# One of eight projection pieces of a head divided in two halves, the second half behind the transposes of the values

## The chip, the cores and the metric

The kernel runs on one core of a Trainium2 chip. That core has TensorE (PE in the profile, with its weight loads apart as PEld), VectorE (DVE), ScalarE (ACT), GpSimd (POOL) and SyncE (SP, which issues most DMAs). Each engine works through its own list of instructions in order, and the engines meet at semaphores. The metric is the device time of one execution in microseconds (us); lower is better.

## The reference, cut to what matters

Four layers run one after the other: two attention layers of a first block, then a gated DeltaNet layer, then a latent attention layer. The change is in the third, the DeltaNet layer. With 16 meta tokens ahead of 512 tokens it computes, for eight heads of width 128:

```
h = rms_norm(x)
z = h @ w_in                                     # q, k, v and gate of every head
q, k, v = silu(causal_dwconv(z[..., :3 * 1024]))
lower  = tril_strict((k * beta) @ k.T * decay)   # per head and chunk of 128 tokens
system = lower + identity
u_base, w_dec = solve(system, [v * beta, k * beta * exp(gc)])
attn   = tril(q @ k.T * decay)
for each chunk:                                  # in order, with a state of 128 x 128
    u = u_base - w_dec @ state
    o = (q * exp(gc)) @ state + attn @ u
    state = state * exp(gc_last) + k_dec.T @ u
out = x + (rms_norm(o) * silu(gate)) @ w_out
```

## The kernel before, in words

Everything of this layer is in class DeltaMixer, with DeltaPrepare ahead of it. No scheduler decides the order: each engine's list is written out by hand, with the same two loops in `tensor`, `scalar`, `vector` and `gpsimd`. The outer loop runs over eleven **turns**, i = -2 to 8, the inner one over twelve **slots**, g = 0 to 11. In a turn up to four heads are at work in different stages:

- `hp` = i + 2 is projected: eight pieces x = 0 to 7 (q, k, v and gate, each in two halves of 264 tokens). A piece is `project(hp, x)` on TensorE: eight contraction steps of 128, which sum into one bank of PSUM, number 4. There is one such bank for all pieces, so piece x + 1 may begin only when ScalarE's `copy_piece` (L2580, d_zp) has taken piece x out; project waits for that on `zc`. Table PIECE says which slot has which piece: piece 4, the first half of the values, is in slot 7, piece 5 in slot 9.
- From the copied pieces VectorE computes the causal convolution `conv` (L2715 and L2718, d_ct), ScalarE its `tanh` (L2591, d_th), VectorE then `silu`, ScalarE the `squares` (L2598, d_sq). ScalarE's tanh of the keys is in slot 7, behind copy_piece of piece 4.
- `hf` = i + 1 gets its key and query products, decays and transposes; `values_T` (L2388 with d_cv) is in slot 8.
- `hs` = i has its triangular system inverted in six levels of two slots. In an even slot TensorE makes `level_products` (L2422), which need VectorE's two subtractions of the level before (L2834, first into d_X and then into d_XT); ScalarE's `copy_level` (L2622, d_BX) takes them out. In the odd slot `inverse_products` (L2433 and L2438) need that copy.
- `hc` = i - 1 goes through the scan over its chunks.

So turn -2 has only a projection, turn -1 a projection and hf, turn 0 these and hs, turns 1 to 5 all four; from turn 6 on nothing is projected. In turn -2 the gate decays are prepared too: `scalar_decays` (L2227 to L2229) on ScalarE, then `vector_decays` (L2211 to L2221) on VectorE, which stands ahead of the last half of the keys' convolution there.

The lines that matter for the order:

```
PIECE = {1: 0, 3: 1, 4: 2, 5: 3, 7: 4, 9: 5, 10: 6, 11: 7}
...
if g in self.PIECE:
    copy_piece(hp, self.PIECE[g])
...
    if hp == 0 and self.PIECE[g] == 4:
        self.prepare.scalar_decays(act)
if g in (5, 7, 11):
    tanh(hp, (5, 7, 11).index(g))
if g in (8, 9):
    squares(hp, g - 8)
```

Of the kernel before, what the change touches and what calls it, by code (L numbers as in the profile page):

```python
# [21 lines left out]
KD = D // P  # L22
# [1895 lines left out]
def chunk_cols(t):  # L1918

    return slice(0, N_META) if t == 0 else slice(N_META + (t - 1) * P, N_META + t * P)  # L1920


def chunk_len(t):
    return N_META if t == 0 else P
# [317 lines left out]
class DeltaMixer:  # L2242
# [4 lines left out]

    SLOTS = 2 * (LEVELS - 1)
    PIECE = {1: 0, 3: 1, 4: 2, 5: 3, 7: 4, 9: 5, 10: 6, 11: 7}
    SCAN = {0: ("o", 0), 1: ("w", 1), 2: ("o", 1), 3: ("w", 2), 4: ("o", 2), 5: ("w", 3), 6: ("o", 3), 7: ("w", 4),  # L2250
            8: ("o", 4)}
    GATED_T = {3: 0, 5: 1, 7: 2, 9: 3, 10: 4}
# [71 lines left out]
    def tensor(self, pe):  # L2324
        nc, s = self.nc, self.s
        ps = s.ps

        def project(h, x):
            i, half = divmod(x, 2)
            if x == 0:  # L2330
                pe.wait_ge(self.w_in[h % 2], 64 * (h // 2 + 1))
            if 8 * h + x:
                before = 8 * h + x - 1
                h0, x0 = divmod(before, 8)
                if x0 < 6:
                    pe.wait_ge(self.zc, 6 * h0 + x0 + 1)
                else:
                    pe.wait_ge(self.gz, 2 * h0 + x0 - 5)
            n = TOK // 2
            for b in range(KD):  # L2340
                ins = nc.tensor.matmul(ps[:, 4, 0:n], s.w[h % 2][:, b, i, :], s.uT[:, b, half * n:(half + 1) * n],  # L2341
                                       start=(b == 0), stop=(b == KD - 1))
            ins.then_inc(self.z, 1)


        def sums(h):
# [148 lines left out]
        def gated_T(h, t):  # L2495
            n, j = chunk_len(t), CH * h + t
            pe.wait_ge(self.y, j + 1)
            pe.wait_ge(self.oc, CH * h + min(t + 2, CH))
            if t == 4:
                pe.wait_ge(self.fin, j)  # L2500
            nc.tensor.transpose(ps[:, 7, 3 * P:3 * P + n], s.y[0:n, t % 2, :], s.ident[0:n, 0:n]).then_inc(self.yT, 1)
# [37 lines left out]
        for i in self.turns():  # L2539
            hs, hf, hp, hc = self.heads(i)  # L2540
            for g in range(self.SLOTS):
                if hs is not None:
                    (inverse_products if g % 2 else level_products)(hs, self.level(g))
                if hc is not None:
                    if g in self.GATED_T:
                        gated_T(hc, self.GATED_T[g])
                    if g in self.SCAN:
                        scan(hc, *self.SCAN[g])
                    if hc == NH - 1:
                        for j in range(2 * g, min(2 * g + 2, len(self.begun))):  # L2550
                            begin_rest(j)
                if hf is not None and g in fold:
                    fold[g](hf)
                if hp is not None and g in self.PIECE:
                    project(hp, self.PIECE[g])
                    if hp == 0 and self.PIECE[g] == 0:
                        self.prepare.gates_T(pe)
                    if hp == 0 and self.PIECE[g] == 3:
                        self.prepare.gate_sums(pe)
                q = self.part_at(i, g)  # L2560
                if q is not None:
                    out_products(q, *self.parts[q])
            if hs is not None:
                solved_products(hs)
# [4 lines left out]
    def scalar(self, act):  # L2569
        nc, s = self.nc, self.s  # L2570
        ps = s.ps
        half = TOK // 2

        def copy_piece(h, x):
            i, part = divmod(x, 2)
            act.wait_ge(self.z, 8 * h + x + 1)
            if i < 3:
                if h:
                    act.wait_ge(self.cn, 12 * (h - 1) + 4 * (i + 1))
                nc.scalar.copy(s.zp[:, i, 3 + part * half:3 + (part + 1) * half], ps[:, 4, 0:half]).then_inc(self.zc, 1)  # L2580
            else:
                if h:
                    act.wait_ge(self.gz, 2 * (h - 1) + part + 1)
                nc.scalar.activation(s.thg[:, part * half:(part + 1) * half], ps[:, 4, 0:half], ACT.Tanh, scale=0.5
                                     ).then_inc(self.gt, 1)

        def tanh(h, i):
            act.wait_ge(self.cn, 12 * h + 4 * (i + 1))
            if 3 * h + i:
                act.wait_ge(self.si, 3 * h + i)  # L2590
            nc.scalar.activation(s.th[:, :], s.ct[:, (3 * h + i) % 2, :], ACT.Tanh, scale=0.5).then_inc(self.ct, 1)  # L2591

        def squares(h, r):
            act.wait_ge(self.si, 3 * h + r + 1)
            if h:
                act.wait_ge(self.sm, h)
            x = s.cq[:, h % 4, :] if r == 0 else s.ck[:, h % 2, :]
            nc.scalar.activation(s.sq[:, r, :], x, ACT.Square, scale=0.5).then_inc(self.sq, 1)  # L2598

        def decays(h):  # L2600
            act.wait_ge(self.gr, h + 1)
            if h:
                act.wait_ge(self.at, h)
            for t in range(CH):
                n = chunk_len(t)
                ins = nc.scalar.activation(s.dm[0:n, chunk_cols(t)], self.place_of(t), ACT.Exp, bias=s.sm[0:n, NGC, h, t:t + 1])
            ins.then_inc(self.dm, 1)

        def copy_first(h):
            act.wait_ge(self.x1T, h + 1)  # L2610
            if h >= 2:
                act.wait_ge(self.bx, 6 * (h - 1))
            nc.scalar.copy(s.X[0:N_META, h % 2, self.first], self.place_of(0))
            nc.scalar.copy(s.X[:, h % 2, self.main], ps[:, 5, :]).then_inc(self.x1c, 1)

        def copy_level(h, l):
            act.wait_ge(self.bx, 6 * h + l - 1)
            if 6 * h + l > 2:
                act.wait_ge(self.xt, 6 * h + l - 2)
            if self.chunks(l)[0] == 0:  # L2620
                nc.scalar.copy(s.BX[0:N_META, self.first], ps[0:N_META, 3, 0:N_META])
            nc.scalar.copy(s.BX[:, self.main], ps[:, 0, :]).then_inc(self.bc, 1)  # L2622

        def copy_wT(h):
            act.wait_ge(self.wd, h + 1)
            if h:
                act.wait_ge(self.ws, LT * h)
            nc.scalar.copy(s.wdT[:, :], ps[:, 1, :]).then_inc(self.wdc, 1)

        def out_squares(h, t):  # L2630
            n, j = chunk_len(t), CH * h + t
            act.wait_ge(self.oc, j + 1)
            if j:
                act.wait_ge(self.os, j)
            if j >= 2:
                act.wait_ge(self.cs, j - 1)
            nc.scalar.activation(s.dump[0:n], s.o[0:n, t % 2, :], ACT.Square, scale=s.fac[0:n, h % 4, FS_ROW, t:t + 1],
                                 accum_out=s.tiny[0:n, 64 + j % 2:65 + j % 2]).then_inc(self.os, 1)

        for i in self.turns():  # L2640
            hs, hf, hp, hc = self.heads(i)
            for g in range(self.SLOTS):
                if hs is not None and g % 2 == 0:
                    copy_level(hs, self.level(g))
                if hc is not None and g in self.SCAN and self.SCAN[g][0] == "o":
                    out_squares(hc, self.SCAN[g][1])
                if hf is not None:
                    if g == 1:
                        decays(hf)
                    if g == 10:  # L2650
                        copy_first(hf)
                if hp is not None:
                    if g in self.PIECE:
                        copy_piece(hp, self.PIECE[g])
                        if hp == 0 and self.PIECE[g] == 2:
                            self.prepare.scalar_gates(act)
                        if hp == 0 and self.PIECE[g] == 4:
                            self.prepare.scalar_decays(act)
                    if g in (5, 7, 11):
                        tanh(hp, (5, 7, 11).index(g))  # L2660
                    if g in (8, 9):
                        squares(hp, g - 8)
            if hs is not None:
                copy_wT(hs)
# [4 lines left out]
    def gpsimd(self, pool):  # L2669
# [21 lines left out]
        for i in self.turns():  # L2691
            hs, hf, hp, hc = self.heads(i)
            for g in range(self.SLOTS):
                if hc is not None and g in self.SCAN and self.SCAN[g][0] == "o":
                    out_rstd(hc, self.SCAN[g][1])
                if hf is not None and g == 0:
# [1255 lines left out]
```

## Time and profile before

| what | value |
|---|---|
| median of 3 runs | 3099.66 us (3099.51 to 3099.98) |
| the profiled execution | 3097.91 us, of which the span is 3096.0 us |
| TensorE busy, share of the span | 2985.6 us, 96% |
| VectorE busy | 1515.0 us, 49% |
| ScalarE busy | 805.2 us, 26% |
| mean granted TensorE clock | 0.986 |

The span runs from the first to the last instruction. Shares are means over four layers with different limits; what a change in one layer is worth is read from that layer's own waits. The eleven turns begin at 2162 us of the span and the last projection piece ends before 2613 us.

### The profile page before, as it was taken

The page shows a single profiled execution, that of the slowest core. Times are in us where ns is not written, and L with a number is a line of the kernel's source. Part 1 is how long each engine was busy: PE and PEld are TensorE (multiplying, and loading weights), DVE is VectorE, ACT ScalarE, POOL GpSimd, SP SyncE. Part 2 cuts the span into 40 slices and gives each one's busy share as a digit, 9 for nine tenths or more (in the row PEclk, how much of TensorE's full clock was granted, in tenths as well). Part 3 has the DMA queues.
Part 4 walks back from the last instruction along what each step waited for, and adds up shares of the span by engine and source line. Part 5 has one row for each costly group of instructions (what it writes and reads, how often), then busy time and mean ns, then how long its engine had stood idle before and what let it go on. Part 6 is the DMA issues. An engine that isn't in the chain of part 4 may idle for free. (4 is left out here: it accounts for less than half of the span.)

```text
span 3096.0 us, 36926 instructions
## 1 busy us (share of the span) xinstructions
PE 2985.6 (96%) x14067; PEld 1912.0 (62%) x14067; DVE 1515.0 (49%) x3451; ACT 805.2 (26%) x2029; POOL 446.5 (14%) x745
## 2 busy tenths in 40 slices
PE   5999999999999999799999999997999999999999
PEld 2445555555555554688787878654788888644444
DVE  2344544645645433656666565443455656443441
ACT  1113323323323321213323233221222222121230
POOL 1221221321312000111202011000001111011100
PEclk8999999999999999899999999998999999999999
DMA  7330001000102200411111212305211110030101
GB/s 246 136 136 28 28 28 55 28 28 28 55 28 89 75 1 34 146 57 55 53 57 55 76 35 85 134 1 142 71 34 28 28 55 28 1 112 28 55 1 55
DMA packets 137432, 186.65 MB, mean 60 GB/s; under 512 B 22285, under 2 KB 90541, under 8 KB 135205
## 3 DMA queue, kind: packets, MB, share of 16 engines
q1 hardware_dynamic: 136056, 184.21, 18.7%
q8 instruction: 113, 1.85, 0.3%
q14 instruction: 63, 0.51, 0.1%
q10 hardware_dynamic: 1200, 0.09, 0.0%
HBM read 174.61 MB, written 9.67 MB: 60 GB/s over the span
## 5 line engine op out<-in xcount | busy, mean ns | idle before, releaser
L488 PE MATMUL a_psP<-a_w,a_uT 128*128 128x512 f32 x1536 | 700.0, 600 | 5.6 <-DMA a_w<-a_w_in 5.6
L488 PEld LDWEIGHTS a_psP<-a_w,a_uT 128*128 128x128 f32 x1536 | 280.4, 192 | 323.0 <-issue 323.0
L737 DVE TENSOR_REDUCE a_small<-a_psS 128x1 f32<-128x768 f32 (+1 forms) x192 | 140.8, 775 | 401.7 <-PE a_psS L516 401.7
L1460 PE MATMUL b_psP<-b_w,b_uT 128*128 128x256 f32 x768 | 183.8, 382 | 1.1 <-DVE b_raw L1743 0.5
L643 ACT ACTIVATE a_e<-a_psS,a_small 128x768 f32<-128x768 f32 (+1 forms) x192 | 144.0, 754 | 139.0 <-DVE a_small L737 138.6
L1460 PEld LDWEIGHTS b_psP<-b_w,b_uT 128*128 128x128 f32 x768 | 141.7, 190 | 23.9 <-issue 3.9
L1780 DVE TENSOR_REDUCE b_small<-b_psS 128x2 f32<-128x512 f32 x64 | 44.3, 692 | 213.2 <-PE b_psS L1517 213.2
L650 ACT COPY a_pT<-a_psS 128x768 f32<-128x768 f32 (+1 forms) x96 | 63.1, 657 | 311.2 <-PE a_psS L525 311.2
L538 PEld LDWEIGHTS a_psO<-a_v,a_pT 128*128 128x128 f32 x896 | 115.1, 192 | 45.9 <-issue 45.9
L1617 ACT ACTIVATE b_e<-b_psS,b_small 128x512 f32<-128x512 f32 x128 | 86.8, 683 | 192.0 <-DVE b_small L1793 190.1
L1624 ACT COPY b_e<-b_psS 128x512 f32<-128x512 f32 x128 | 71.9, 587 | 228.7 <-PE b_psS L1527 147.5
L1460 PE MATMUL b_psP<-b_wt,b_us 128*128 128x256 f32 x512 | 122.4, 386 | 3.9 <-DVE b_wt L1690 3.9
L2341 PE MATMUL d_ps<-d_uT,f_place 128*128 128x264 f32 x512 | 120.4, 388 | 3.2 <-ACT d_zp L2580 1.9
L2341 PE MATMUL d_ps<-d_uT,d_w 128*128 128x264 f32 x512 | 121.5, 391 | 1.6 <-DVE d_yT L2736 0.9
L516 PE MATMUL a_psS<-a_kT,a_qT 64*128 64x256 f32 (+1 forms) x640 | 122.4, 492 | 0.0
L538 PE MATMUL a_psO<-a_v,a_pT 128*128 128x128 f32 x896 | 115.5, 275 | 0.0
L713 POOL TENSOR_TENSOR a_small<-a_small,a_eps_sum 128x1 f32<-128x1 f32 x96 | 18.4, 192 | 650.1 <-ACT a_dump L654 650.1
L1460 PEld LDWEIGHTS b_psP<-b_wt,b_us 128*128 128x128 f32 x512 | 96.0, 192 | 22.2 <-issue 6.6
L2341 PEld LDWEIGHTS d_ps<-d_uT,f_place 128*128 128x128 f32 x512 | 94.8, 190 | 21.0 <-ACT d_zp L2580 4.0
L2341 PEld LDWEIGHTS d_ps<-d_uT,d_w 128*128 128x128 f32 x512 | 95.9, 192 | 18.4 <-DVE d_yT L2736 2.1
L654 ACT ACTIVATE a_dump<-a_psO,a_small 128x128 f32<-128x128 f32 x96 | 35.3, 368 | 203.4 <-PE a_psO L538 203.4
L800 DVE TENSOR_TENSOR a_work<-a_work 128x256 f32<-128x256 f32 x96 | 86.4, 939 | 0.4
(475 smaller groups left out, 5243.6 us busy)
## 6 DMA issues: line engine op xcount, KB each, us to landing
a_w<-a_w_in SPq DMA_DIRECT2D x16, 2048.0 KB, 8.5
b_w<-b_w_in SPq DMA_DIRECT2D x48, 512.0 KB, 3.9
a_yT<-mod_w SPq DMA_DIRECT2D x8, 1536.0 KB, 8.4
a_yT<-mod_w SPq DMA_DIRECT2D x8, 1024.0 KB, 18.7
b_yT<-b_w_in SPq DMA_DIRECT2D x16, 512.0 KB, 3.8
f_place<-bias_table SPq DMA_DIRECT2D x64, 128.0 KB
f_place<-a_w_in SPq DMA_DIRECT2D x16, 512.0 KB, 6.3
d_w<-a_w_in SPq DMA_DIRECT2D x16, 512.0 KB, 6.6
```

Source lines behind the costliest of these rows:

```text
L488: ins = nc.tensor.matmul(s.psP[:, x % 2, :], s.uT[:, a, t * P:(t + 1) * P], w[:, a, :], start=(a == 0), stop=(a == KD - 1))
L516: ins = nc.tensor.matmul(self.score_banks(k, keys)[:, a:b], s.qT[rows, h, t * P:(t + 1) * P], s.kT[rows, g % 2, h, keys.start + a:keys.sta ...
L538: ins = nc.tensor.matmul(s.psO[:, 0:P], s.pT[:, k * P:(k + 1) * P], s.v[:, g % 2, keys.start // P + k, h * P:(h + 1) * P], start=(k == 0), ...
L643: nc.scalar.activation(s.e[:, k, 0:n], self.score_banks(k, keys), ACT.Exp, bias=self.nm[i % 2][:, k:k + 1], accum_out=self.r[i % 4][:, k:k ...
L650: nc.scalar.copy(s.pT[:, 0:n], self.score_banks(0, keys)).then_inc(self.wTr, 1)
L737: nc.vector.tensor_reduce(self.nm[i % 2][:, k:k + 1], self.score_banks(k, keys), AX_X, ALU.max, negate=True).then_inc(self.mx, 1)
L800: nc.vector.tensor_tensor(r5[:, :, :, half, :], x5[:, :, :, 1 - half, :], sin, ALU.mult).then_inc(self.sined, 1)
L1460: ins = nc.tensor.matmul(out, lhsT, rhs, start=(a == 0), stop=(a == 3))
L1617: nc.scalar.activation(s.e[:, k, :].rearrange("p (b r c) -> p r b c", b=8, c=8), s.psS[:, k, :].rearrange("p (r b c) -> p r b c", b=8, c=8 ...
L1624: nc.scalar.copy(s.e[:, k, :], s.psS[:, k, :]).then_inc(self.wTr, 1)
L1780: nc.vector.tensor_reduce(self.m_ctx, ctx, mybir.AxisListType.XY, ALU.max).then_inc(self.cm, 1)
L2341: ins = nc.tensor.matmul(ps[:, 4, 0:n], s.w[h % 2][:, b, i, :], s.uT[:, b, half * n:(half + 1) * n], start=(b == 0), stop=(b == KD - 1))
```

## The change

In slot 7 TensorE issues only the first four contraction steps of piece 4. The other four are issued in slot 8, behind the level products, the scan and the transposes of the values. Only the last step raises the semaphore for ScalarE, so ScalarE's copy of piece 4 is moved to slot 8 as well, behind copy_level and out_squares and ahead of squares. The decays of turn -2, which were tied to that copy, stay in slot 7. Tables of the other engines are not touched.

```
+    SPLIT = 7
...
-        def project(h, x):
+        def project(h, x, b0=0, b1=KD):
...
-            if 8 * h + x:
+            if b0 == 0 and 8 * h + x:
...
-            for b in range(KD):
+            for b in range(b0, b1):
...
-            ins.then_inc(self.z, 1)
+            if b1 == KD:
+                ins.then_inc(self.z, 1)
...
-                if hp is not None and g in self.PIECE:
+                if hp is not None and g == self.SPLIT:
+                    project(hp, self.PIECE[g], 0, KD // 2)
+                elif hp is not None and g == self.SPLIT + 1:
+                    project(hp, self.PIECE[g - 1], KD // 2, KD)
+                elif hp is not None and g in self.PIECE:
...
-                    if g in self.PIECE:
+                    if g == self.SPLIT + 1:
+                        copy_piece(hp, self.PIECE[g - 1])
+                    elif g in self.PIECE and g != self.SPLIT:
                         copy_piece(hp, self.PIECE[g])
                         if hp == 0 and self.PIECE[g] == 2:
                             self.prepare.scalar_gates(act)
-                        if hp == 0 and self.PIECE[g] == 4:
-                            self.prepare.scalar_decays(act)
+                    if hp == 0 and g == self.SPLIT:
+                        self.prepare.scalar_decays(act)
```

Line numbers of the changed kernel are one to eight higher. TensorE's rows of turn 1, slots 7 to 9, before (L2341 is a piece, L2422 the level products, L2489 and L2492 the scan, L2388 the transposes of the values, L2433 and L2438 the inverse products):

```order
L2341 MATMUL d_ps<-d_uT,d_w 128x264 x8
L2422 MATMUL d_ps<-d_X,d_BT 128x128 x4
L2489 MATMUL d_ps<-d_state,d_cq 128x128
L2492 MATMUL d_ps<-d_u,d_attT 128x128
L2388 MATMUL d_ps<-f_identity,d_cv 16x128
L2388 MATMUL d_ps<-f_identity,d_cv 128x128 x4
L2433 MATMUL d_ps<-d_BX,d_XT 128x128 x4
L2438 MATMUL d_ps<-d_XT,d_BX 128x128 x4
```

The same place of the changed kernel:

```order
L2342 MATMUL d_ps<-d_uT,d_w 128x264 x4
L2424 MATMUL d_ps<-d_X,d_BT 128x128 x4
L2491 MATMUL d_ps<-d_state,d_cq 128x128
L2494 MATMUL d_ps<-d_u,d_attT 128x128
L2390 MATMUL d_ps<-f_identity,d_cv 16x128
L2390 MATMUL d_ps<-f_identity,d_cv 128x128 x4
L2342 MATMUL d_ps<-d_uT,d_w 128x264 x4
L2435 MATMUL d_ps<-d_BX,d_XT 128x128 x4
L2440 MATMUL d_ps<-d_XT,d_BX 128x128 x4
```

Four of the eight steps moved from ahead of the level products to behind the transposes; nothing else moved on TensorE.

ScalarE's rows of turn -2, from the copy of piece 3 to the copy of piece 5, before (d_zp is a copied piece, d_small the decays, d_th a tanh, d_sq a square):

```order
L2580 COPY d_zp<-d_ps 128x264 [waits op_mod_b_in]
L2227 ACTIVATE d_small<-d_small 128x40 [waits op_mod_cols]
L2228 ACTIVATE d_small<-d_small 128x40
L2229 ACTIVATE d_small<-d_ps 128x40
L2591 ACTIVATE d_th<-d_ct 128x528 [waits op_h_in2,op_h_in0]
L2598 ACTIVATE d_sq<-d_cq 128x528 [waits op_h_in2]
L2580 COPY d_zp<-d_ps 128x264 [waits op_mod_b_in]
```

The same place of the changed kernel:

```order
L2227 ACTIVATE d_small<-d_small 128x40 [waits op_mod_cols]
L2228 ACTIVATE d_small<-d_small 128x40
L2229 ACTIVATE d_small<-d_ps 128x40
L2597 ACTIVATE d_th<-d_ct 128x528 [waits op_h_in2,op_h_in0]
L2586 COPY d_zp<-d_ps 128x264 [waits op_mod_b_in]
L2604 ACTIVATE d_sq<-d_cq 128x528 [waits op_h_in2]
L2586 COPY d_zp<-d_ps 128x264 [waits op_mod_b_in]
```

The copy of piece 4, first of these rows before, now stands behind the three decays and the tanh of the keys.

ScalarE's rows of turn -1, from the first tanh on, before and then changed:

```order
L2591 ACTIVATE d_th<-d_ct 128x528 [waits op_h_in2,op_h_in0]
L2580 COPY d_zp<-d_ps 128x264 [waits op_h_in0,op_mod_b_in]
L2591 ACTIVATE d_th<-d_ct 128x528 [waits op_h_in2,op_h_in0]
```

```order
L2597 ACTIVATE d_th<-d_ct 128x528 [waits op_h_in2,op_h_in0] x2
L2586 COPY d_zp<-d_ps 128x264 [waits op_h_in0,op_mod_b_in]
L2604 ACTIVATE d_sq<-d_cq 128x528 [waits op_mod_w_in0,op_h_in2]
```

Here too the copy of piece 4 changed places with the tanh of the keys; in turns 0 to 5 it also comes behind copy_level.

## Rows read from the trace of the kernel before

**Rows 1.** The page, part 1: engine, busy us (share of the span), instructions.

```profile
PE 2985.6 (96%) x14067; PEld 1912.0 (62%) x14067; DVE 1515.0 (49%) x3451; ACT 805.2 (26%) x2029; POOL 446.5 (14%) x745
```

**Rows 2.** Waits of TensorE, 2160 to 2740 us: us in total, times, longest.

```profile
PE d_ps L2433 <- ACT d_BX L2622: 4.0, 7, 0.7
```

**Rows 3.** Timeline of TensorE, turn 1, slots 7 to 9: start us, us, instruction, [idle before].

```profile
2334.29 3.73 PE L2341 MATMUL d_ps<-d_uT,d_w 128*128 128x264 f32 x16
2337.86 1.05 PE L2422 MATMUL d_ps<-d_X,d_BT 128*128 128x128 f32 x8
...
2340.62 0.60 PE L2433 MATMUL d_ps<-d_BX,d_XT 128*128 128x128 f32 x3 [0.72 <-ACT d_BX L2622]
```

**Rows 4.** Timeline of ScalarE in the same stretch.

```profile
2339.45 0.65 ACT L2591 ACTIVATE d_th<-d_ct 128x528 f32<-128x528 f32 x1 [1.02 <-DVE d_ct L2718]
2340.00 0.57 ACT L2622 COPY d_BX<-d_ps 128x512 f32<-128x512 f32 x1
```

**Rows 5.** Timeline of VectorE in the same stretch.

```profile
2336.55 0.68 DVE L2834 TENSOR_TENSOR d_XT<-d_XT,d_ps 128x512 f32<-128x512 f32 x1
```

**Rows 6.** Timelines of VectorE and TensorE in turn 6, where level products wait.

```profile
2632.72 0.67 DVE L2834 TENSOR_TENSOR d_XT<-d_XT,d_ps 128x512 f32<-128x512 f32 x1
2633.53 1.13 PE L2422 MATMUL d_ps<-d_X,d_BT 128*128 128x128 f32 x8 [0.61 <-DVE d_XT L2834]
```

**Rows 7.** Timelines of VectorE and TensorE in turn 0, slots 7 to 9.

```profile
2275.08 0.68 DVE L2834 TENSOR_TENSOR d_XT<-d_XT,d_ps 128x512 f32<-128x512 f32 x1
2276.69 1.05 PE L2422 MATMUL d_ps<-d_X,d_BT 128*128 128x128 f32 x8
...
2278.45 0.71 PE L2433 MATMUL d_ps<-d_BX,d_XT 128*128 128x128 f32 x4 [0.16 <-ACT d_BX L2622]
```

**Rows 8.** Timelines of VectorE, ScalarE and TensorE in turn -2, around piece 4's copy.

```profile
2182.36 0.20 DVE L2213 TENSOR_TENSOR d_small<-d_ps,d_small 128x40 f32<-128x40 f32 x1
...
2183.09 0.38 ACT L2580 COPY d_zp<-d_ps 128x264 f32<-128x264 f32 x1 [1.96 <-PE d_ps L2341]
2183.37 0.24 ACT L2227 ACTIVATE d_small<-d_small 128x40 f32<-128x40 f32 x1
...
2186.03 0.64 ACT L2591 ACTIVATE d_th<-d_ct 128x528 f32<-128x528 f32 x1 [2.21 <-DVE d_ct L2718]
...
2183.53 3.83 PE L2341 MATMUL d_ps<-d_uT,f_place 128*128 128x264 f32 x16 [0.47 <-ACT d_zp L2580]
```

**Rows 9.** Timelines of ScalarE and TensorE in turn -1, around piece 4's copy.

```profile
2224.04 0.38 ACT L2580 COPY d_zp<-d_ps 128x264 f32<-128x264 f32 x1 [3.37 <-PE d_ps L2341]
2225.17 0.64 ACT L2591 ACTIVATE d_th<-d_ct 128x528 f32<-128x528 f32 x1 [0.75 <-DVE d_ct L2718]
2225.72 0.63 ACT L2598 ACTIVATE d_sq<-d_cq 128x528 f32<-128x528 f32 x1
...
2224.47 2.27 PE L2341 MATMUL d_ps<-d_uT,d_w 128*128 128x264 f32 x9
```

**Rows 10.** Stretches: us, busy us (instructions) of PE, PEld, DVE, ACT, POOL, clock, DMA.

```profile
1262.40:1265.50 3.10, 0.06 (x1) 0.00 (x0) 2.96 (x3) 2.84 (x5) 1.93 (x2) 0.91 1.03 403
1265.50:1268.40 2.90, 2.88 (x7) 2.33 (x8) 1.61 (x3) 1.63 (x4) 2.74 (x6) 0.50 0.62 186
1195.80:1202.00 6.20, 3.59 (x10) 1.72 (x10) 1.64 (x3) 0.72 (x3) 0.94 (x3) 1.00 0.00 0
2298.20:2360.50 62.30, 61.53 (x410) 53.82 (x409) 36.78 (x98) 14.24 (x40) 8.86 (x16) 1.00 0.14 35
2364.10:2367.40 3.30, 3.30 (x20) 2.98 (x19) 2.30 (x11) 0.00 (x0) 1.01 (x1) 0.50 0.35 86
```

**Rows 11.** Timeline of TensorE: the sums of squares, slot 0 of turns 1, 2, 3.

```profile
2298.18 1.07 PE L2356 MATMUL d_ps<-d_masks,d_sq 128*16 128x1 f32 x9
...
2360.56 0.63 PE L2356 MATMUL d_ps<-d_masks,d_sq 128*16 128x1 f32 x5
...
2424.48 0.74 PE L2356 MATMUL d_ps<-d_masks,d_sq 128*16 128x1 f32 x6
```

## The prediction

> **What bounds the kernel now.** The page's busy shares come first: TensorE is busy for 96% of the span, VectorE for 49%, ScalarE for 26% [rows 1]. The time is TensorE's list of matmuls plus its gaps. So the next view is who TensorE waits for in the DeltaNet layer, and there one line bears on the place that is edited: the inverse products (L2433) wait seven times for ScalarE's copy_level (d_BX, L2622), 4.0 us in total and 0.7 at most [rows 2]. Six of these waits stand in slot 9 of turns 0 to 5, behind the transposes of the values: 0.16 us in turn 0 [rows 7], 0.72 or 0.73 in each of turns 1 to 5 [rows 3]. Together that is 3.8 us, and this is all that moving work into these gaps could save.
>
> The timelines of turn 1 show why the gap is there. TensorE ends piece 4, makes the level products, one step of the scan and the transposes, and is done at 2340.62 - 0.72 = 2339.90 [rows 3]. ScalarE can't yet have copied the level products: it works in order, and ahead of copy_level stands the tanh of the keys, which waits for VectorE's convolution until 2339.45. Copy_level then runs from 2340.00 to 2340.57 [rows 4]. The reader is to see that the gap ends by VectorE's and ScalarE's lists, not by anything that TensorE does between 2334 and 2340.
>
> **The change in turns 1 to 5.** No matmul is added or removed: sixteen rows of 128x264 take 2337.86 - 2334.29 = 3.57 us [rows 3], so half a piece is 1.78 us. It leaves its place ahead of the level products and comes behind the transposes. What was its first place hiding? The level products need VectorE's subtraction into d_XT of the level before. This begins at 2336.55 [rows 5]. Where level products wait for it, in turn 6, they start 2633.53 - 2632.72 = 0.81 us behind its start [rows 6]. So they can't start before 2337.36. Now they start at 2337.86, half a microsecond later, and nothing is seen to wait; with the half piece gone TensorE comes to them at 2334.29 + 1.78 = 2336.07 and waits 1.29 us. VectorE is not made earlier by that.
>
> From the level products' start to the transposes' end is 2339.90 - 2337.86 = 2.04 us [rows 3]. The second half then ends at 2337.36 + 2.04 + 1.78 = 2341.18, where the inverse products now start at 2340.62: 0.56 us later. This counts the transposes to the end of their record (0.71 us for five, of which the next matmul can overlap some 0.17 if the flow goes on), so the lower bound is 0.4. I take 0.5. The old gap is filled, a larger one opens in front of the level products, and for five turns the sum is +2.5 us (2.0 to 2.8). Copy_level still ends at 2340.57, ahead of the new start, and costs nothing. Piece 4's copy by ScalarE now comes behind copy_level and out_squares; it is taken while TensorE makes the inverse products (1.9 us), and piece 5 needs it only behind those, so it costs nothing; without that cover it would cost its 0.4 us.
>
> **Turn 0.** The same sum: d_XT's subtraction at 2275.08, level products from 2275.89 instead of 2276.69, 2278.45 - 0.16 - 2276.69 = 1.60 us to the transposes' end, half a piece: 2279.27 against 2278.45 [rows 7]. That is 0.82, with the overlap 0.65; I take +0.7.
>
> **Turns -2 and -1.** Here the edit to ScalarE's list decides. There is only one PSUM bank for pieces, so piece 5 waits for the copy of piece 4, and that copy now stands behind the tanh of the keys, which waits for VectorE's whole key convolution. In turns -2 and -1 TensorE has nearly nothing else to do.
>
> In turn -2 the copy began at 2183.09, and piece 5 0.44 us later [rows 8]. Now ScalarE does the decays first. These need VectorE's row at 2182.36, which ends at 2182.56; they begin then at about 2182.62 and not at 2183.37, 0.75 earlier, and so does all that hangs on them (VectorE's decays, the rest of the convolution, tanh): tanh at 2186.03 - 0.75 = 2185.28 [rows 8]. ScalarE begins its next instruction 2225.72 - 2225.17 = 0.55 behind a tanh [rows 9], so the copy begins at 2185.83: 2.74 us later than before. If the decays don't begin earlier, it is 3.49. I take +2.7. Behind it every piece of turn -2 waits for the copy or the gate of the one before, so nothing is caught up.
>
> In turn -1 the copy began at 2224.04 and piece 5 at 2224.47; tanh ran from 2225.17, and the next instruction began at 2225.72, where the copy now stands [rows 9]: +1.7 us. VectorE's list ahead of that tanh is unchanged, and the second half of piece 4 ends at about the time that it did, since the transposes only change places with it. I see no bound far from this.
>
> **The clock.** The new gap of turn -2 is 2.7 + 0.5 = 3.2 us without a matmul. The nearest row is the gap before 1265.5: 3.1 us with 0.06 busy, and behind it the granted clock is 0.50, the lower level of 1.2 GHz, for about three microseconds. A gap of 2.2 us at 1195.8 has 1.00 behind it, and the 62.3 us that hold turn 1's gap of 0.72 have 1.00 throughout [rows 10]. So turn -2 is likely to get such a drop and turn -1, with 1.7 us, is not. Its price stands in the distance of the sums of squares: 2424.48 - 2360.56 = 63.92 us with a stretch at 0.50 [rows 10], 2360.56 - 2298.18 = 62.38 without [rows 11], so 1.5 us. Drops stand behind the sums of squares in some turns too; with all later work shifted, one of them may come or go.
>
> Sum: 2.5 + 0.7 + 2.7 + 1.7 = 7.6, with the drop 9.1 us. The profiled execution's 3097.91 us would become 3107.0. The median of the runs shown is 1.75 us above it, about one drop of the clock; I add the same 9.1 to the median: 3108.8 us.
>
> **The rivals.**
>
> 1. No drop in turn -2, or an old one goes: +7.6 or, with both, +6.1, so 3107.3 or 3105.8. For it: only some low stretches in these rows are followed by a drop. Against it: the nearest gap is. 22%.
> 2. Two drops more, the second behind turn -1's gap: +10.6, so 3110.3. The gap of 2.2 us without one speaks against it. 14%.
> 3. Not slower: the gaps of slot 9 are filled. This needs d_XT's subtraction to begin by 2336.07 - 0.81 = 2335.26, 1.3 us before its row [rows 5]; below that point each turn gives back its 0.72, 3.8 us in all, against 4.4 of turns -2 and -1: +0.6 without a drop, 3100.3, which can't be told from no change (0.2% is 6.2 us, about what a measurement can tell). VectorE's list holds nothing that would start earlier. 5%.
> 4. Faster by over 0.2% would need more than all gaps of slot 9 and two clock drops fewer. 2%.
> 5. The clock drops in each of turns 0 to 5, behind the new gap of 1.3 us before the level products: six times 1.5 on top, +18, so 3118. The 0.7 us gaps leave the clock at 1.00 [rows 10]. The Trainium skill (TensorE: Matmul & The Clock Gate, section "A second HAM failure mode: psum-queue depth-cycling") says that frequent short idling between groups of matmuls can make the clock swing; by that rule the sum would be this rival's, and the trace of before, with such gaps in every turn and no drop behind them, does not agree. 3%.
>
> My forecast has what is left, 54%.
>
> **How the numbers follow.** The forecast's own range is 8.1 to 10.5 us (turn -2 at 2.7 or 3.5, the other terms at their bounds). The range to 8 in 10 has to take in rivals 1 and 2: from 3105.4 to 3111.0. Slower by over 0.2% means over 3105.9: the forecast, rivals 2 and 5 and two thirds of rival 1 give 0.54 + 0.14 + 0.03 + 0.08 = 0.79, rounded to 0.8. Within 0.2%: rival 3, the rest of rival 1 and some error in the terms, 0.18. Faster: 0.02.
>
> **What would show each step.** In the profile after, TensorE should wait for ScalarE's d_zp by 3.2 us in turn -2 and 1.7 in turn -1 at the start of piece 5; in turns 0 to 5 the waits for d_BX should be gone, and level products should wait some 0.9 to 1.3 us for d_XT (L2834's line moved by eight). The clock should read 0.50 for some three microseconds behind the first of these gaps. From the start of turn 1's sums to turn 2's, both at full clock, it should be 62.9 us and not 62.4. The prediction is wrong if the level products don't wait, if piece 5 of turn -2 begins less than 2 us later, or if more than one clock drop comes or goes.

## The result and the profile after

The changed kernel takes 3108.03 us (median of 7 runs, 3106.96 to 3109.94), the kernel before, run beside it, 3099.51 (7 runs, 3095.65 to 3099.98). The ratio is 1.0029 with a 95% interval of 1.0019 to 1.0039: slower by 8.5 us in the medians, some 9 by the ratio.

The page, the line that answers to [rows 1]:

```profile
PE 2989.9 (96%) x14067; PEld 1915.7 (62%) x14067; DVE 1514.6 (49%) x3451; ACT 804.4 (26%) x2029; POOL 445.2 (14%) x745
```

TensorE has the same 14067 matmuls and is busy 4.3 us longer; the span grew by 11.3 us in this pair of profiled executions (3107.3 against 3096.0). So most of the loss is waiting, and some of it matmuls that ran slower. Which waits, TensorE's list of the DeltaNet layer says (us in total, times, longest), the view of [rows 2]:

```profile
PE d_ps L2424 <- DVE d_XT L2842: 9.3, 10, 1.1
PE d_ps L2342 <- ACT d_zp L2586: 6.6, 6, 3.2
PE d_ps L2342 <- DVE d_yT L2744: 1.9, 2, 0.9
...
PE d_ps L2435 <- ACT d_BX L2628: 0.2, 1, 0.2
```

The waits for d_BX in front of the inverse products (L2435 now, 4.0 us before) are all but gone, as the change would have it. In their place the level products wait ten times for d_XT, and pieces wait up to 3.2 us for a copy. Before, these two lines were:

```profile
PE d_ps L2422 <- DVE d_XT L2834: 2.8, 4, 1.1
PE d_ps L2341 <- ACT d_zp L2580: 2.3, 5, 0.5
```

So four of the ten waits for d_XT, 2.8 us, were there before; they are those of turn 6.

Turns -2 and -1, the rows that answer to [rows 8, 9]; timelines of ScalarE and TensorE:

```profile
2182.83 0.24 ACT L2227 ACTIVATE d_small<-d_small 128x40 f32<-128x40 f32 x1 [1.46 <-DVE d_small L2213]
...
2185.49 0.64 ACT L2597 ACTIVATE d_th<-d_ct 128x528 f32<-128x528 f32 x1 [2.20 <-DVE d_ct L2726]
2186.03 0.36 ACT L2586 COPY d_zp<-d_ps 128x264 f32<-128x264 f32 x1
...
2186.45 5.52 PE L2342 MATMUL d_ps<-d_uT,f_place 128*128 128x264 f32 x16 [3.15 <-ACT d_zp L2586]
...
2229.76 0.64 ACT L2597 ACTIVATE d_th<-d_ct 128x528 f32<-128x528 f32 x1 [4.50 <-DVE d_ct L2726]
2230.31 0.36 ACT L2586 COPY d_zp<-d_ps 128x264 f32<-128x264 f32 x1
...
2230.72 3.61 PE L2342 MATMUL d_ps<-d_uT,d_w 128*128 128x264 f32 x15 [1.57 <-ACT d_zp L2586]
```

Read them from the bottom of each of the two groups (a contraction step is two rows of the profile, so a whole piece is x16, half of one x8): piece 5 waits for the copy, the copy stands right behind the tanh of the keys, and the tanh waits for VectorE's convolution. TensorE's own rows show the second effect: in turn -2 the sixteen rows of piece 5 took 5.52 us where they took 3.83 before. The clock of the stretches around them (columns as in [rows 10]):

```profile
2183.40:2186.30 2.90, 0.00 (x0) 0.00 (x0) 2.11 (x9) 0.81 (x3) 0.00 (x0) 1.00 0.00 0
2186.60:2189.70 3.10, 3.10 (x9) 2.42 (x10) 0.27 (x1) 0.34 (x1) 0.00 (x0) 0.58 0.01 3
2229.20:2230.70 1.50, 0.00 (x0) 0.00 (x0) 1.50 (x4) 0.94 (x3) 0.00 (x0) 1.00 0.00 0
2230.80:2234.00 3.20, 3.20 (x15) 2.75 (x16) 0.39 (x1) 0.41 (x1) 0.00 (x0) 1.00 0.00 0
```

Behind the gap of 3.15 us the granted clock is down (0.58 is a mean of the two levels, mostly the lower), behind the one of 1.57 it is not.

Turn 1, which answers to [rows 3]; timeline of TensorE:

```profile
2344.16 1.95 PE L2342 MATMUL d_ps<-d_uT,d_w 128*128 128x264 f32 x8
2347.24 1.13 PE L2424 MATMUL d_ps<-d_X,d_BT 128*128 128x128 f32 x8 [1.13 <-DVE d_XT L2842]
...
2349.20 1.95 PE L2342 MATMUL d_ps<-d_uT,d_w 128*128 128x264 f32 x8
2350.98 0.72 PE L2435 MATMUL d_ps<-d_BX,d_XT 128*128 128x128 f32 x5
```

From the start of piece 4 to the inverse products it is 2350.98 - 2344.16 = 6.82 us; before it was 2340.62 - 2334.29 = 6.33. The gap behind the transposes is closed and one of 1.13 us has opened ahead of the level products.

### The profile page after: what moved, and what is told of

The parts are those of the page before. It is cut to its first block and busy times, and to the rows that moved or that the text cites. A ratio compares the mean times of both kernels' runs of the same rounds, so it can differ in the third digit from the quotient of the medians.

```text
span 3107.3 us, 36926 instructions
## 1 busy us (share of the span) xinstructions
PE 2989.9 (96%) x14067; PEld 1915.7 (62%) x14067; DVE 1514.6 (49%) x3451; ACT 804.4 (26%) x2029; POOL 445.2 (14%) x745
```

## The experiments

All are against the kernel before on the same chip. A median of the kernel before was 3098.73 us beside the first four, 3098.95 beside the next four and 3099.02 beside the last two.

**1. The split in turns 0 to 5 alone.**

```
-                if hp is not None and g == self.SPLIT:
+                if hp is not None and hp >= 2 and g == self.SPLIT:
...
-                    if g == self.SPLIT + 1:
+                    if hp >= 2 and g == self.SPLIT + 1:
```

> The changed kernel with the split, and the later copy of piece 4, only for heads 2 to 7, so in turns 0 to 5; turns -2 and -1 as before the change. Theory A (two separate losses: in turns -2 and -1 ScalarE's copy behind the tanh of the keys, in turns 0 to 5 the wait for d_XT that the half piece had covered): the waits for d_zp of 3.2 and 1.6 us are gone, the waits of 0.8 and 1.1 us for d_XT stay; +0.7 + 5 x 0.5 = about +3 us against the kernel before, plus or minus one drop of the clock (1.5). Theory B (all of the loss comes from the first two turns and the clock drop behind them): within 1 us of the kernel before. Theory C (a divided piece costs in itself, the same in each of eight turns): 6/8 of +8.5, about +6 us.

Measured 3102.15 us, +3.4; ratio 1.0010 (1.0001 to 1.0019). TensorE's waits:

```profile
PE d_ps L2424 <- DVE d_XT L2842: 9.3, 10, 1.1
PE d_ps L2342 <- ACT d_zp L2586: 2.3, 5, 0.5
```

The waits for d_XT are the changed kernel's, those for d_zp are the old ones again. That is theory A's size. B, no loss in turns 0 to 5, doesn't fit the waits, and its 1 us lies only near the lower edge of the interval (1.0001 is 0.3 us); C's +6 lies at the edge of the interval (1.0019 is 5.9 us), and the next run decides on it.

**2. Only ScalarE's later copy, for all heads; piece 4 whole in slot 7.**

```
-                if hp is not None and g == self.SPLIT:
-                    project(hp, self.PIECE[g], 0, KD // 2)
-                elif hp is not None and g == self.SPLIT + 1:
-                    project(hp, self.PIECE[g - 1], KD // 2, KD)
-                elif hp is not None and g in self.PIECE:
+                if hp is not None and g in self.PIECE:
```

> Only ScalarE's part of the change: piece 4 is issued whole in slot 7 as before, but its copy stands in slot 8 as in the changed kernel, for all heads. Theory A: the waits for d_zp in turns -2 and -1 are as in the changed kernel (3.2 and 1.6 us) and the clock drops behind the first; in turns 0 to 5 the wait for d_BX of 0.7 us is back and none for d_XT: +4.4, with the drop +5.9 us against the kernel before. Theory C (the divided matmuls cost): near 0. Theory D (the later copy costs in every turn): over +8.

Measured 3107.44 us, +8.7; ratio 1.0025 (1.0015 to 1.0034). No matmul is divided here and the loss is nearly all there, so theory C falls. The waits:

```profile
PE d_ps L2342 <- ACT d_zp L2582: 6.6, 6, 3.2
PE d_ps L2435 <- ACT d_BX L2624: 4.0, 7, 0.7
PE d_ps L2424 <- DVE d_XT L2838: 2.8, 4, 1.1
```

They are as theory A has them, with the old 4.0 us for d_BX, but the median is 2.8 us above its +5.9, and so it meets the number of theory D (the later copy costs in every turn, over +8). The turns speak against D: from the sums of squares of one turn to those of the next, at full clock, it is 62.40 us in this run (2303.05 to 2365.45), as before (62.38). The last two experiments ask where the 2.8 us are from.

**3. Seven of the eight steps stay, turns 0 to 5.**

```
-                    project(hp, self.PIECE[g], 0, KD // 2)
+                    project(hp, self.PIECE[g], 0, KD - 1)
...
-                    project(hp, self.PIECE[g - 1], KD // 2, KD)
+                    project(hp, self.PIECE[g - 1], KD - 1, KD)
```

(on top of the first experiment's edit)

> As the first of these kernels (heads 2 to 7 only), but seven of the eight contraction steps stay in slot 7 and one is moved. One step is 0.45 us, less than the 0.5 us by which the level products came later than d_XT allowed. Theory A: the level products come as early as d_XT allows and hardly wait; the inverse products start when they did, since ScalarE's copy of the level products is no earlier; the wait for d_BX shrinks from 0.7 to about 0.3 us, because the moved step lies in it, and the rest stands ahead of the level products; time as before, within 1 us, plus or minus one drop of the clock. Theory C: about +6 us.

Measured 3098.15 us; ratio 1.0000 (0.9991 to 1.0009). The time is as expected: a divided piece costs nothing in itself as long as what is moved fits into the slack ahead of d_XT. The wait was not as expected:

```profile
2342.06 1.09 PE L2424 MATMUL d_ps<-d_X,d_BT 128*128 128x128 f32 x8
...
2343.98 0.61 PE L2342 MATMUL d_ps<-d_uT,d_w 128*128 128x264 f32 x2
2345.28 1.16 PE L2435 MATMUL d_ps<-d_BX,d_XT 128*128 128x128 f32 x8 [0.68 <-ACT d_BX L2628]
```

It is 0.68 us and not 0.3. That expectation counted the moved step as filler of the gap and forgot that it is no longer ahead of the level products: TensorE's list up to the inverse products holds the same work in any order, and a gap at its end that another engine sets stays as long as it was. A split of this piece, which stands ahead of the gap, could give nothing back while copy_level ends when it does.

**4. The tanh behind copy_level, with no split** (from the kernel before).

```
                 if hs is not None and g % 2 == 0:
                     copy_level(hs, self.level(g))
+                    if hp is not None and g == 8:
+                        tanh(hp, 1)
...
-                    if g in (5, 7, 11):
+                    if g in (5, 11) or g == 7 and hs is None:
```

> The kernel before without any split; only ScalarE's tanh of the keys is moved in turns 0 to 5, from slot 7 to directly behind copy_level of slot 8. Theory A (the gap of slot 9 is ScalarE's order: copy_level waits behind a tanh that waits for VectorE): copy_level runs as soon as the level products are out, the waits of 0.16 and 5 x 0.72 us for d_BX are gone, and as VectorE's list is not touched nothing takes their place: about -4 us against the kernel before, plus or minus one drop of the clock. Rival (the gap only moves to another wait, for example to the level products of slot 10): no change within 1 us.

Measured 3095.40 us, -3.3; ratio 0.9989 (0.9980 to 0.9998). ScalarE and TensorE in turn 1:

```profile
2345.18 0.59 ACT L2622 COPY d_BX<-d_ps 128x512 f32<-128x512 f32 x1 [0.51 <-PE d_ps L2422]
2345.69 0.65 ACT L2591 ACTIVATE d_th<-d_ct 128x528 f32<-128x528 f32 x1
...
2345.43 0.71 PE L2388 MATMUL d_ps<-f_identity,d_cv 128*16 128x128 f32 x5
2345.97 1.06 PE L2433 MATMUL d_ps<-d_BX,d_XT 128*128 128x128 f32 x8
```

Copy_level now waits for the level products and for nothing else, the inverse products follow the transposes without a gap, and 4.0 us of waits for d_BX are down to 0.2. A turn at full clock takes 61.40 us (2493.25 to 2554.65) where it took 62.38; TensorE is idle for 0.05 us of it and no longer for 0.77, and the rest of the difference is shorter busy time, which was not traced further. **The same kernel once more**, with the last two runs:

> The kernel before with the tanh of the keys directly behind copy_level in turns 0 to 5, once more on another occasion, since its gain of 3.3 us stands just clear of what a measurement can tell. Theory A: again about -4 us, within one drop of the clock. Rival (the first result was chance): no change within 1 us.

Measured 3094.87 us, -4.2; ratio 0.9984 (0.9975 to 0.9993). Both intervals lie below 1, so the gain, some 0.1%, is real, and this version beats both kernels.

**5. The gap of turn -2 filled with needless matmuls** (the changed kernel with them added; what they write is read by nobody).

```
                     project(hp, self.PIECE[g - 1], KD // 2, KD)
+                    if hp == 0:
+                        for b in range(KD - 2):
+                            nc.tensor.matmul(ps[:, 1, 0:TOK // 2], s.w[0][:, b, 0, :], s.uT[:, b, 0:TOK // 2], start=True, stop=True)
```

> The changed kernel, with twelve rows of needless matmuls of 128x264 (six steps, 2.7 us of work, into a bank that nothing uses then) in turn -2 behind piece 4, where TensorE had waited 3.15 us for d_zp. Piece 5 can't start earlier, so only the clock can change. Theory A (the gap is followed by a drop of the clock, and the drop costs 1.5 us): the granted clock behind it stays 1.00, sixteen rows of piece 5 take 3.8 us and not 5.5; the whole time 1.5 us shorter than the changed kernel, +7.0 against the kernel before, plus or minus one drop elsewhere. Rival (the drop comes from what ran before the gap): piece 5 takes 5.5 us as in the changed kernel.

Measured 3106.84 us, +7.9; ratio 1.0025 (1.0016 to 1.0034).

```profile
2183.50 2.83 PE L2562 MATMUL d_ps<-d_uT,f_place 128*128 128x264 f32 x12
2186.82 3.83 PE L2342 MATMUL d_ps<-d_uT,f_place 128*128 128x264 f32 x16 [0.49 <-ACT d_zp L2589]
```

Piece 5 starts as late as in the changed kernel, and its sixteen rows take 3.83 us again, not 5.52. So the drop there is the gap's, and costs 1.7 us at its place. The profiles of experiments 2 and 8, in which this gap is open too, have the drop again (5.51 us for the sixteen rows), that of experiment 9, where it is filled, has not (3.83). In the whole time the difference to the changed kernel (+7.9 against +8.5) is too small for these intervals.

**6. Six of the eight steps moved, turns 0 to 5.**

```
-                    project(hp, self.PIECE[g], 0, KD // 2)
+                    project(hp, self.PIECE[g], 0, 2)
...
-                    project(hp, self.PIECE[g - 1], KD // 2, KD)
+                    project(hp, self.PIECE[g - 1], 2, KD)
```

(also on top of the first experiment's edit)

> The split for heads 2 to 7 only, as in the first experiment, but six of the eight steps are moved behind the transposes and two stay. Theory A (all that is moved beyond the 0.5 us of slack before d_XT is lost, since what is moved stands ahead of the inverse products and the level products come no earlier): each further step costs 0.45 us per turn, two steps 0.9 us in six turns, +5.4 on top of the four steps' +3.4, about +8.5 us against the kernel before; the level products wait 2.0 us for d_XT in turns 1 to 5, 1.7 in turn 0. If that wait makes the clock drop too, up to 9 us more. Theory C (a divided piece costs a fixed amount): as with four steps, +3.4.

Measured 3119.42 us, +20.5; ratio 1.0065 (1.0053 to 1.0078). The waits are those of theory A, 1.73 us in turn 0 and 2.02 or 2.03 in turns 1 to 5. In turns 1 and 5 the clock drops right behind them, in the other four not; turn 1:

```profile
2336.00:2340.40 4.40, 2.58 (x20) 2.09 (x18) 4.37 (x9) 0.49 (x2) 1.94 (x3) 1.00 0.00 0
2340.50:2343.70 3.20, 3.10 (x14) 3.06 (x15) 2.98 (x7) 1.02 (x2) 0.00 (x0) 0.52 0.02 5
```

The waits cost what theory A says: turns 3 and 4, each with one stretch at the lower clock, take 65.27 us from sums to sums, where such a turn took 63.92 before, so 1.35 (four steps' 0.5 and two times 0.45 are 1.4). The rest is the clock, and more of it than the 9 us that the expectation allowed: the mean granted clock of the five runs is 0.9816, against 0.9860 of the kernel before beside them. What is missing to full speed, times the span, is an estimate of what the lower clock costs, since TensorE is busy for 96% of the span and at 0.50 gets about half as much done (piece 5 of turn -2: 5.52 against 3.83 us, the clock at 0.58 on average); it is 57.4 us against 43.5, so 13.9 of the 20.5. Most of these further drops do not stand behind the new waits but behind the sums of squares at the start of a turn.

**7. The split of turns 0 to 5 together with the moved tanh** (experiments 1 and 4).

> The split of four steps for heads 2 to 7, together with the tanh of the keys directly behind copy_level in turns 0 to 5. Theory A (with the split the inverse products are held by TensorE's own list, which waits for d_XT, and no longer by copy_level): moving the tanh gains nothing here, though it gained 3.3 us without the split; time as with the split alone, +3.4 against the kernel before, within 1.5. Rival (the two add up): +3.4 - 3.3 = 0.

Measured 3102.68 us, +3.7; ratio 1.0009 (1.0000 to 1.0017): the split alone gave +3.4. By the time alone the rival's 0 lies at the edge of the interval; the turns decide. At full clock one takes 62.77 us here (2300.46 to 2363.23), with the split alone 62.78 (2299.18 to 2361.96), with the moved tanh alone 61.40: the two don't add up. ScalarE and TensorE in turn 1:

```profile
2340.82 0.59 ACT L2628 COPY d_BX<-d_ps 128x512 f32<-128x512 f32 x1 [5.25 <-PE d_ps L2424]
...
2339.66 1.13 PE L2424 MATMUL d_ps<-d_X,d_BT 128*128 128x128 f32 x8 [1.13 <-DVE d_XT L2844]
...
2341.61 1.95 PE L2342 MATMUL d_ps<-d_uT,d_w 128*128 128x264 f32 x8
2343.40 0.83 PE L2435 MATMUL d_ps<-d_BX,d_XT 128*128 128x128 f32 x6
```

Copy_level is done at 2341.41, two microseconds before the inverse products; those are held by TensorE's own list, which had waited for d_XT.

**8 and 9. Split and later copy for heads 0 and 1 alone; then the same with both gaps filled.**

```
-                if hp is not None and g == self.SPLIT:
+                if hp is not None and hp < 2 and g == self.SPLIT:
...
-                    if g == self.SPLIT + 1:
+                    if hp < 2 and g == self.SPLIT + 1:
...
+                    for b in range((KD - 2, 3)[hp]):
+                        nc.tensor.matmul(ps[:, 1, 0:TOK // 2], s.w[hp][:, b, 0, :], s.uT[:, b, 0:TOK // 2], start=True, stop=True)
```

(the two lines with the extra matmuls in the second kernel only; what they write is read by nobody)

> The changed kernel with split and later copy only for heads 0 and 1, so in turns -2 and -1; turns 0 to 5 as before the change. Theory A: waits for d_zp of 3.15 and 1.57 us, the clock drop behind the first, the waits for d_BX of 0.7 us are back: +4.4, with the drop +5.9 us against the kernel before, plus or minus one drop. If the later copy alone (+8.7 with the copy moved for all heads) has a cost in turns 0 to 5 too, this one is lower than that by more than 2 us.

> Split and later copy only for heads 0 and 1, as in the run that gave +9.1 us, with needless matmuls in both gaps: six steps behind piece 4 in turn -2, three in turn -1 (12 and 6 rows of 128x264 into a bank that nothing uses then). Piece 5 starts no earlier. Theory A (what that run has over the 4.4 us of its two waits is the clock): no drop behind the gap of turn -2, and +4.4 us against the kernel before, plus or minus two drops. Rival (the later copy has a further cost that is not the clock): still +9.

Measured 3108.06 us, +9.1, ratio 1.0028 (1.0019 to 1.0038), and with the gaps filled 3103.85 us, +4.8, ratio 1.0013 (1.0005 to 1.0022). The waits without filling:

```profile
PE d_ps L2342 <- ACT d_zp L2586: 6.6, 6, 3.2
PE d_ps L2435 <- ACT d_BX L2628: 4.0, 7, 0.7
```

The first kernel of the two loses as much as the one with the later copy for all heads (+8.7), so that copy costs nothing in turns 0 to 5, as the prediction had it; the turns of experiment 2 say the same. And the second loses what the two late starts of piece 5 cost, 4.4 us. Some 4 us lie between the two, though their intervals overlap a little. The granted clock of every run accounts for them. Its mean is 0.9844 over the ten runs without the filling and 0.9856 over the eleven with it; by the estimate of experiment 6 the lower clock costs 48.5 and 44.6 us, which is 3.9 of the 4.1 us between the two mean times. In the kernel before beside them it costs 43.5 and 44.1; without the clock the two losses are 4.0 and 4.5 us, so the two waits. That more than one drop goes with the filling fits the profiles too: in those of experiments 5 and 9 the drop behind the sums of squares of turn -1 is missing as well. Why the filling should reach that far was not tried.

## Why the prediction was right

**Turns 1 to 5: right.** Forecast was a wait of 0.9 to 1.3 us for d_XT and the inverse products 0.5 us later; measured 1.13 us and 6.82 - 6.33 = 0.49 us at the place. From the sums of squares of one turn to those of the next, at full clock on both sides, it should be 62.9 us; those of turns 2 and 3 are 62.77 us apart, against 62.38 for turns 1 and 2 before [rows 11], so the turn as a whole lost 0.39, and five such turns some 2.0 us, the lower bound of the forecast's 2.5 (turn 1, which the forecast named, took 65.80, with the clock down in a part of it):

```profile
2370.82 0.85 PE L2358 MATMUL d_ps<-d_masks,d_sq 128*16 128x1 f32 x7
2433.59 1.07 PE L2358 MATMUL d_ps<-d_masks,d_sq 128*16 128x1 f32 x9
```

**Turn 0: right.** Forecast +0.7; piece 4's start to the inverse products is 2285.40 - 2279.33 = 6.07 us, against 2278.45 - 2273.13 = 5.32 [rows 7], and the turn as a whole lost 0.6. The first row is the kernel before:

```profile
2273.13 3.73 PE L2341 MATMUL d_ps<-d_uT,f_place 128*128 128x264 f32 x16
...
2279.33 1.95 PE L2342 MATMUL d_ps<-d_uT,f_place 128*128 128x264 f32 x8
...
2285.40 0.83 PE L2435 MATMUL d_ps<-d_BX,d_XT 128*128 128x128 f32 x6
```

Experiments 3, 1 and 6 bear out the mechanism: one, four and six moved steps give -0.6, +3.4 and +20.5 us, the last with 13.9 us of clock in it.

**Turns -2 and -1: right.** Forecast were waits of 3.2 and 1.7 us, measured 3.15 and 1.57. The decays did begin earlier, behind VectorE's row, so the lower of the two bounds held. From the start of piece 4 (before, then changed) to that of piece 5 it was 4.30 and is 6.98 us in turn -2, so 2.7 more, and was 4.29 and is 5.95 in turn -1, so 1.7 more:

```profile
2179.23 3.83 PE L2341 MATMUL d_ps<-d_uT,f_place 128*128 128x264 f32 x16
...
2220.18 3.83 PE L2341 MATMUL d_ps<-d_uT,d_w 128*128 128x264 f32 x16
```

```profile
2179.47 3.83 PE L2342 MATMUL d_ps<-d_uT,f_place 128*128 128x264 f32 x16
...
2224.77 2.05 PE L2342 MATMUL d_ps<-d_uT,d_w 128*128 128x264 f32 x8
```

That ScalarE's order is the cause and not the divided piece is shown by experiment 2 against 1.

**The clock: right at the place and in the mean, wrong in the profile.** The drop behind turn -2's gap came, and experiment 5 ties it to the gap; it cost 5.52 - 3.83 = 1.69 us, forecast 1.5. For the rest the prediction allowed one drop either way and named more than one, come or gone, as a sign of being wrong. In the profiled pair that sign is there. From the sums of squares of one turn to those of the next it is, in us and with the granted clock of the turn:

| turn | -1 | 0 | 1 | 2 | 3 | 4 | 5 |
|---|---|---|---|---|---|---|---|
| before | 42.17, 0.96 | 59.65, 0.97 | 62.38, 1.00 | 63.92, 0.97 | 62.39, 1.00 | 63.92, 0.97 | 62.39, 1.00 |
| changed | 43.82, 0.96 | 60.24, 0.97 | 65.80, 0.95 | 62.77, 1.00 | 64.40, 0.97 | 64.28, 0.97 | 64.30, 0.97 |

Turn 1 got two drops, turns 3 and 5 one each, turn 2 lost its own; all stand behind the sums of squares, none behind a new gap. Where the clock is the same (turns 0 and 4), the change costs 0.6 and 0.4 us. That the total comes out as forecast even so rests on the mean over runs: the granted clock of the changed kernel's seven runs is 0.9854 on average, that of the kernel before beside the experiments 0.9858 to 0.9862, which by the estimate of experiment 6 is 1.2 to 2.4 us more, so about one drop. That the other drops nearly cancel was not reasoned for; to that extent the total is luck. Where they fall from run to run isn't settled. They are also why the losses of turns -2 and -1 alone (+9.1) and of turns 0 to 5 alone (+3.4) add up to more than the changed kernel's +8.5: without the clock, by the same estimate, they are 4.0 and 3.0 us, and the changed kernel's is 7.1 to 8.4, where the forecast without its drop was 7.6.

The sum as measured is 2.7 + 1.7 for the first turns, 0.6 for turn 0, five times 0.4 and the drop's 1.7: 8.7 us, beside 9.1 forecast and 8.5 in the medians. Two sums of the prediction don't come out: two thirds of rival 1's 22% are 0.15 and not 0.08, which makes 0.86 and not 0.79 for slower, and the bounds that it gives for its terms add up to 8.6 to 10.3 us, not 8.1 to 10.5.

**The rivals.** The filled gap (3) fell by the waits for d_XT. But it was wrong in itself too: it has each turn give back its 0.72 us once d_XT is early enough, and the moved half stood ahead of the gap, while copy_level would still have ended at 2340.57 [rows 4], behind a tanh that waits for VectorE. The inverse products could not have started earlier than they did. Experiment 3 shows it: the level products don't wait for d_XT there, and still the gap stays at 0.68 us and no time is won. The drop behind turn -1's gap (2) did not come, but the one row that spoke against it, a gap of 2.2 us with the clock up, was a weak one, as the last section shows. The clock's swing behind each turn's gap (5) fell in the changed kernel, where turn 2, with its gap of 1.13 us, took 62.77 us at full clock, but came in part with the gaps of 2.0 us in experiment 6. The rule of the Trainium skill that stood beside that rival (TensorE: Matmul & The Clock Gate, section "A second HAM failure mode: psum-queue depth-cycling") is by this not borne out by the gaps of 1.13 us, and agrees with the lower clock behind two of the five gaps of 2.0 us.

## What to carry to other kernels

Where another engine's list sets the end of a gap on the busiest engine, moving the busy engine's own work from ahead of the gap into it wins nothing: find what stands ahead of the releasing instruction on the releasing engine, and move that. Here one line in ScalarE's list was worth some 4 us, and the split of TensorE's work with its later copy cost 8.5. Before moving work, ask what it hid at its old place, here the wait for a subtraction that was over only half a microsecond before; and look at the first turns of a pipeline by themselves, where most stages are empty and an order that is free later puts the other engines' chain in front of the next step.

## What the runs showed of the hardware

The length of a gap alone doesn't say whether the granted clock falls behind it. In the profiles none of the changed kernel's gaps of 1.13 us (turns 1 to 5) was followed by the lower level, nor its gap of 1.57 us in turn -1; all three open gaps of 3.15 us in turn -2 were (changed kernel, experiments 2 and 8). Around 2 us it went either way: of the five gaps of 2.0 us of experiment 6 two were followed by it. And ahead of the layer that was changed, in code that is the same in all twelve kernels, a gap of 2.16 us, the one at 1195.8 in [rows 10], was followed by the lower level in four of the twelve profiled executions (experiments 2, 4, 8 and the repeat of 4). The eight rows that follow, in the kernel before and in experiment 8, where they start at the same time of the span:

```profile
1198.78 3.67 PE L577 MATMUL a_psS<-a_w,a_yT 128*128 128x512 f32 x8 [0.45 <-ACT a_yT L660]
```

```profile
1198.78 5.37 PE L577 MATMUL a_psS<-a_w,a_yT 128*128 128x512 f32 x8 [0.45 <-ACT a_yT L660]
```

The clock also falls without a gap of that size: behind the sums of squares of turn -1, matmuls of one column, it fell in the kernel before after a stretch in which TensorE was busy for 3.54 of 3.80 us. It did so in ten of the twelve profiles, and not in those of experiments 5 and 9, the two with turn -2's gap filled (the first two rows are of the kernel before, the third of experiment 5):

```profile
2196.40:2200.20 3.80, 3.54 (x35) 3.33 (x35) 1.31 (x3) 0.92 (x2) 1.26 (x1) 1.00 0.63 165
2200.30:2203.60 3.30, 3.30 (x10) 2.64 (x9) 0.47 (x5) 1.26 (x5) 0.60 (x1) 0.50 1.20 290
```

```profile
2199.60:2206.00 6.40, 6.14 (x47) 5.55 (x47) 1.78 (x8) 2.19 (x7) 1.96 (x1) 1.00 0.86 214
```

What decides it was not tried. A change of the size of a drop, some 1.6 us, should not be read from one profile: the first projection piece of the changed layer starts anywhere from 2160.89 to 2165.31 us of the span in the twelve profiles, though all that runs before it is the same.
